# Scores of the two attention maps as 64-row products on the two halves of the array, 512 keys at a time

## The chip, the cores and the metric

The kernel runs on one core of a Trainium2 chip. The metric is the device time of one execution in microseconds (us). The median of three runs before the change is 3685.9 us.

## The reference, cut to what matters

One decoder layer is computed for a prompt of 1024 tokens and for eight samples of four new tokens each. Its mixer A is differential attention: each of its 4 heads has two maps of width 64 and one value of width 128.

```python
s = jnp.einsum('bqhmd,bkhmd->bmhqk', q, k) * (HEAD_DIM ** -0.5)
s = s - alibi_slopes(A_HEADS)[:, None, None] * dist     # causal mask: -1e30
p = jax.nn.softmax(s, axis=-1)
w = p[:, 0] - lam * p[:, 1]
o = jnp.einsum('bhqk,bkhe->bqhe', w, va)
```

Mixer B is a windowed attention over 8 heads of width 64, with softmax weights that the kernel gets from one softmax per head with a fixed additive table. After the mixers come an output projection and a layer of experts, which the change does not touch.

## The kernel before

The program runs in phases with a barrier between them: the input projection, then attend_both, then the sample half of mixer B, the routing, and the experts. The change lies in attend_both alone. That phase does two things side by side: the attention of the prompt for both mixers, and the attention of the samples in mixer A over their paged cache.

The prompt is worked off in eight units. A unit is one head of A with its two maps, or a pair of heads of B; either way it has 128 rows of queries and of keys, 64 for each of two maps. A unit has eight row tiles of 128 queries, in the order 7, 0, 6, 1, 5, 2, 4, 3. Row tile i needs its (i + 1) * 128 first keys, so long tiles (640 to 1024 keys) and short tiles (128 to 512 keys) alternate. There are 64 tiles n: 32 of A, then 32 of B. In step n, the same loop also takes one chunk of four cache pages: past_scores and the bias of chunk n, transpose_past of chunk n-8, past_values of chunk n-9. Every engine has its order written out by hand:

- TensorE, in step n: the scores of map 0 of tile n+1 (call it S0, line 669), the transposes of the first two groups of tile n (T, line 682), the scores of map 1 of tile n+1 (S1), any other transposes, past_values (line 743), weigh_values of tile n (W, line 693), transpose_past (line 724), past_scores (line 705).
- VectorE: bias_scores of both maps of tile n+1 (line 799: adds the table, writes the negated scores to SBUF and finds the minimum), combine of tile n+1 (lines 808 to 816; in A it makes the weighted difference of the two maps), output of tile n, bias_past of chunk n (line 837), take_max in each eighth step.
- ScalarE: the exponentials of map 0 of tile n+1 (exps, line 923), take_weights_T of the first two groups of tile n (line 932: copies the transposed weights from PSUM, which W waits for), the exponentials of map 1 of tile n+1, any other take_weights_T, in each eighth step past_exps (line 938: one exponential over 4100 columns), take_past_T.

S0 and S1 use all 128 rows of the array. The query tile q has a copy for each map, in which the 64 rows of the other map are zero; GpSimd clears these rows at the start of the phase (line 648), and the first loads wait for it (semaphore zeroed). Both maps' scores go to the same two PSUM banks, 0 and 1, so S1 waits until bias_scores of map 0 is done. In A the transposes of tile n wait for combine of tile n. In B they wait for the exponentials, and there are twice as many.

Of the kernel before, what the change touches and what calls it, by code (L numbers as in the profile page):

```python
# [16 lines left out]
P = 128  # L17
# [11 lines left out]
HD = 64  # L29
# [426 lines left out]
def attend_both(nc, io, sems, ident, bank, neg_lam):  # L456

    with ExitStack() as ctx:
        def sb(name, shape, dt=F32):
            return ctx.enter_context(nc.sbuf_tensor(f"{name}_ps", shape, dt))  # L460

        def sem(name):
            return sems(f"{name}_ps")
# [19 lines left out]
        def groups(n):  # L483
            return -(-(row_tile(n) + 1) // 4)

        group_before = [0]
        for n in range(N):
# [4 lines left out]

        q = [sb(f"q{u}", [P, 2, SEQ]) for u in range(2)]
        k = [sb(f"k{u}", [P, SEQ]) for u in range(2)]
# [3 lines left out]
        wT = sb("weights_T", [P, 2, QT, P])  # L498
        neg_max = sb("neg_max", [P, 2, 2])
        den = sb("den", [P, 4, 2])  # L500
        rden = sb("rden", [P, 4, 2])
        r2 = sb("r2", [P, 2])
        o = sb("o", [P, OUT, P])
        gate = sb("gate", [P, 2 * N + CHUNKS + DB])

# [23 lines left out]
        loaded = [sem(f"unit_loaded{u}") for u in range(2)]  # L529
        zeroed = sem("zeroed")  # L530
        s_in_psum = sem("s_in_psum")
# [38 lines left out]
        def _(sp):  # L570
            def load_unit(t):
                buf, unit = t % 2, t % UNITS
                a = t < UNITS
                first_q, first_k = (0, 4) if a else (8, 12)
                rows = io["va"] if a else io["vb"]
                for m in range(2):
                    half = slice(m * HD, (m + 1) * HD)
                    sp.dma_start(q[buf][half, m, :], io["qkT"][first_q + unit, half, 0:SEQ]).then_inc(loaded[buf], 16)
                sp.dma_start(k[buf][:, :], io["qkT"][first_k + unit, :, 0:SEQ]).then_inc(loaded[buf], 16)
                if a:  # L580
                    sp.dma_start(strip[buf][:, 0, :], io["strips"][unit, :, :]).then_inc(loaded[buf], 16)
                else:
                    sp.dma_start(strip[buf][:, :, :],
                                 io["strips"][4 + 2 * unit:6 + 2 * unit, :, :].rearrange("m p c -> p m c")).then_inc(loaded[buf], 16)
                sp.dma_start(v[buf][:, :, :],
                             rows[0:SEQ, unit * P:(unit + 1) * P].rearrange("(j p) e -> p j e", p=P)).then_inc(loaded[buf], 16)
# [17 lines left out]
            sp.dma_start(pages[:, :], io["page_table"]).then_inc(pages_loaded, 16)  # L604
            sp.wait_ge(zeroed, 4)
            load_unit(0)
# [20 lines left out]
        def _(pool):  # L627
# [17 lines left out]

            for buf in range(2):
                for m in range(2):
                    nc.gpsimd.memset(q[buf][(1 - m) * HD:(2 - m) * HD, m, :], 0.0).then_inc(zeroed, 1)
            pool.wait_ge(pages_loaded, 16)
# [11 lines left out]
        def _(pe):  # L661
            def scores(n, m):
                buf, i = n // QT % 2, row_tile(n)
                if n % QT == 0 and m == 0:
                    pe.wait_ge(loaded[buf], 80 * (n // QT // 2 + 1))
                since(pe, s_biased, 2 * n + m)
                for c in range(0, (i + 1) * P, 512):
                    width = min(512, (i + 1) * P - c)
                    ins = nc.tensor.matmul(bank[:, c // 512, 0:width], q[buf][:, m, i * P:(i + 1) * P],
                                           k[buf][:, c:c + width], start=True, stop=True)  # L670
                ins.then_inc(s_in_psum, 1)

# [86 lines left out]

            scores(0, 0)  # L760
            scores(0, 1)
            pe.wait_ge(consts_loaded, 64)
            for n in range(CHUNKS + 10):
                t, s = n // C_A, n % C_A
                tile = n < N
                every = maps(n) * groups(n) if tile else 0
                if n + 1 < N:
                    scores(n + 1, 0)
                for x in range(min(2, every)):
                    transpose_group(n, x)  # L770
                if n + 1 < N:
                    scores(n + 1, 1)
                for x in range(2, every):
                    transpose_group(n, x)
                if 0 <= n - 9 < CHUNKS:
                    past_values(n - 9)
                if s == 1 and t > 1:
                    fold(t - 2)
                if s == 1 and 1 <= t <= DB:
                    transpose_new(t - 1)  # L780
                if s == 3 and t < DB:
                    new_scores(t)
                if tile:
                    weigh_values(n)
                if 0 <= n - C_A < CHUNKS:
                    transpose_past(n - C_A)
                if n < CHUNKS:
                    past_scores(n)

        @block.vector  # L790
        def _(dve):
            def bias_scores(n, m):
                buf, L = n // QT % 2, (row_tile(n) + 1) * P
                dve.wait_ge(s_in_psum, 2 * n + m + 1)
                if n % QT == 0:
                    dve.wait_ge(loaded[buf], 80 * (n // QT // 2 + 1))
                since(dve, wT_in_psum, group_before[n - 1] if n else 0)
                nc.vector.memset(gate[:, 2 * n + m:2 * n + m + 1], 0.0)
                nc.vector.tensor_tensor_reduce(
                    e[:, n % 2, m, 0:L], bank[:, 0:2, :].rearrange("p b c -> p (b c)")[:, 0:L],  # L800
                    strip[buf][:, m % maps(n), SEQ - L:SEQ], -1.0, 3e38, ALU.add, ALU.min,
                    neg_max[:, n % 2, m:m + 1]).then_inc(s_biased, 1)

# [27 lines left out]
            def bias_past(m):  # L831
# [3 lines left out]
                at = slice(c * 4 * P, (c + 1) * 4 * P)  # L835
                nc.vector.memset(gate[:, 2 * N + m:2 * N + m + 1], 0.0)
                nc.vector.tensor_tensor_reduce(es[:, at], bank[:, 5, :], bias[:, at], -1.0, 3e38, ALU.add, ALU.min,
                                               mins[:, c:c + 1]).then_inc(biased, 1)

            def bias_new(t):  # L840
                dve.wait_ge(new_scored, t + 1)
                since(dve, e_new_transposed, t)
                at = slice(KEYS, KEYS + DQ)
                nc.vector.memset(gate[:, 2 * N + CHUNKS + t:2 * N + CHUNKS + t + 1], 0.0)
                nc.vector.tensor_tensor_reduce(es[:, at], bank[:, 5, 0:DQ], bias[:, at], -1.0, 3e38, ALU.add, ALU.min,
# [41 lines left out]
            dve.wait_ge(setup, 11)  # L887
            bias_scores(0, 0)
            bias_scores(0, 1)
            combine(0)  # L890
            new_keys(0)
            dve.wait_ge(bias_loaded, 16)
            for n in range(CHUNKS + 10):
                t, s = n // C_A, n % C_A
                if n + 1 < N:
                    bias_scores(n + 1, 0)
                    bias_scores(n + 1, 1)
                if s == 1 and 1 <= t <= DB:
# [19 lines left out]
        def _(act):  # L918
            def exps(n, m):
                L = (row_tile(n) + 1) * P  # L920
                act.wait_ge(s_biased, 2 * n + m + 1)
                since(act, o_ready, n - 3)
# [1552 lines left out]
```

## Time and profile before

| | |
|---|---|
| median of three runs (lowest, highest) | 3685.9 us (3684.55, 3686.02) |
| span of the profiled execution, first to last instruction | 3683.9 us |
| median of the runs less that span | 2.0 us |
| attend_both, its tiles | about 370 to 920 us of the span |
| in the page: TensorE busy | 3206.2 us, 87% |
| VectorE busy | 2776.0 us, 75% |
| ScalarE busy | 1194.5 us, 32% |

A run's time holds a little more than the span between the first and the last instruction. Busy time is the union of an engine's instructions; matmuls are pipelined and their ends are modelled, so the starts of neighbouring ones tell more than their durations. Shares are averages over phases with different limits, so the phase of the change is read by itself.

### The profile page before, as it was taken

Reading aid. Unit: us, or ns where it says so; the run is one execution under the profiler, and the core shown is the slowest. Engines: PE = TensorE matmul, PEld = TensorE weight load, DVE = VectorE, ACT = ScalarE, POOL = GpSimd, SP = SyncE. Lnnn points to the kernel's source line nnn. Section 1 sums busy time; section 2 is a strip of 40 time slices with the busy share of each in tenths; the row PEclk is TensorE's granted clock in tenths of the full one; section 3 lists DMA queues with packets and bytes.
Section 4 is the critical chain, followed back from the end, with each engine's and each line's share of the span. In section 5 each row is a group of like instructions: output and inputs, shape, how many; then the busy total and the mean of one; then the engine's idle time right before and its main releaser. Section 6 shows DMA issues by size and latency. Waiting matters only on the chain. (4 is left out here: it accounts for less than half of the span.)

```text
span 3683.9 us, 63681 instructions
## 1 busy us (share of the span) xinstructions
PE 3206.2 (87%) x22587; PEld 2843.2 (77%) x22587; DVE 2776.0 (75%) x6688; ACT 1194.5 (32%) x2269; POOL 1217.5 (33%) x1214
## 2 busy tenths in 40 slices
PE   7999588999367778647579999999999999999998
PEld 5777355666135556547479999999999999999998
DVE  6553455333124889899679999999999999999998
ACT  5443244444122322259622222222122122222221
POOL 0000122222120000000055565555655565555554
PEclk9999799999678888879889999999999999999999
DMA  4322789887676655307799999999999999999997
GB/s 146 117 66 73 254 275 335 274 297 240 240 265 208 205 194 212 120 26 220 214 365 356 330 343 349 330 348 354 332 344 341 344 348 337 342 348 327 348 342 274
DMA packets 405555, 993.05 MB, mean 270 GB/s; under 512 B 37938, under 2 KB 165908, under 8 KB 404052
## 3 DMA queue, kind: packets, MB, share of 16 engines
q0 software_dynamic: 150048, 595.57, 44.8%
q1 hardware_dynamic: 252932, 383.53, 30.2%
q10 hardware_dynamic: 2368, 11.54, 0.8%
q8 instruction: 87, 1.43, 0.2%
q14 instruction: 120, 0.98, 0.1%
HBM read 911.56 MB, written 146.44 MB: 287 GB/s over the span
## 5 line engine op out<-in xcount | busy, mean ns | idle before, releaser
L2118 PE MATMUL banks<-x_hi,u_hi 128*128 128x320 f32 x2048 | 634.1, 310 | 52.6 <-DVE x_lo L2207 52.6
L2131 PE MATMUL banks<-coef_hi,v_hi 128*128 128x320 f32 x2048 | 633.7, 309 | 6.9 <-issue 6.0
L2118 PE MATMUL banks<-x_lo,u_hi 128*128 128x320 f32 x2048 | 633.9, 310 | 0.0
L2118 PE MATMUL banks<-x_hi,u_lo 128*128 128x320 f32 x2048 | 633.8, 309 | 0.0
L2131 PE MATMUL banks<-coef_lo,v_hi 128*128 128x320 f32 x2048 | 633.5, 309 | 0.0
L2131 PE MATMUL banks<-coef_hi,v_lo 128*128 128x320 f32 x2048 | 633.4, 309 | 0.0
L2079 POOL DMA_INDIRECT uv_row<-in_v_rows,expert_tok x384 | 477.6, 1244 | 385.4 <-DVE y_tok L2261 335.1
L2079 POOL DMA_INDIRECT uv_row<-in_u_rows,expert_tok x384 | 462.9, 1205 | 347.7 <-DVE dots L2235 295.9
L2261 DVE SCALAR_TENSOR_TENSOR y_tok<-uv_row,share,y_tok 128x1024 f32<-128x1024 f32 x415 | 530.3, 1278 | 0.7
L2235 DVE CUSTOM_DVE_ANT_0 uv_row<-uv_row,x_tok 128x1024 f32<-128x1024 f32 x416 | 506.2, 1218 | 0.0
L2118 PEld LDWEIGHTS banks<-x_hi,u_hi 128*128 128x128 f32 x2048 | 385.3, 188 | 52.8 <-DVE x_lo L2207 52.8
L2175 ACT CAST coef_hi<-gelu 128x640 fp32r<-128x640 f32 x128 | 93.4, 729 | 985.4 <-DVE gelu L2224 985.4
L2131 PEld LDWEIGHTS banks<-coef_hi,v_hi 128*128 128x128 f32 x2048 | 385.0, 188 | 7.3 <-issue 7.3
L2118 PEld LDWEIGHTS banks<-x_lo,u_hi 128*128 128x128 f32 x2048 | 385.4, 188 | 0.0
L2118 PEld LDWEIGHTS banks<-x_hi,u_lo 128*128 128x128 f32 x2048 | 385.3, 188 | 0.0
L2131 PEld LDWEIGHTS banks<-coef_lo,v_hi 128*128 128x128 f32 x2048 | 385.0, 188 | 0.0
L2131 PEld LDWEIGHTS banks<-coef_hi,v_lo 128*128 128x128 f32 x2048 | 384.9, 188 | 0.0
L2278 DVE TENSOR_TENSOR y_T<-y_T,banks 128x320 f32<-128x320 f32 x512 | 249.7, 488 | 90.8 <-PE banks L2131 48.2
L635 POOL DMA_DIRECT2D values_ps<-in_cache_v x256 | 138.7, 542 | 427.6 <-issue 419.2
L1847 PE MATMUL banks<-gated_i,onehot_i 128*128 128x128 f32 x1280 | 163.6, 282 | 90.4 <-DVE gated_i L1835 50.7
L1847 PEld LDWEIGHTS banks<-gated_i,onehot_i 128*128 128x128 f32 x1280 | 151.2, 194 | 103.0 <-issue 103.0
L2201 ACT ACTIVATE gelu<-banks 128x320 f32<-128x320 f32 x256 | 111.1, 434 | 349.6 <-PE banks L2118 345.1
(256 smaller groups left out, 5408.2 us busy)
## 6 DMA issues: line engine op xcount, KB each, us to landing
keys_ps<-in_cache_k SPq DMA_DIRECT2D x256, 256.0 KB, 4.8
values_ps<-in_cache_v POOLq DMA_DIRECT2D x256, 256.0 KB, 4.6
uv_raw<-in_u SPq DMA_DIRECT2D x128, 512.0 KB, 7.5
uv_raw<-in_v SPq DMA_DIRECT2D x128, 512.0 KB, 7.6
scratch_gates<-stage SPq DMA_DIRECT2D x10, 4096.0 KB, 23.6
gates<-scratch_gates SPq DMA_DIRECT2D x128, 320.0 KB, 6.4
out_win_k_out<-in_state_k POOLq DMA_DIRECT2D x8, 4088.0 KB, 15.1
out_win_v_out<-in_state_v POOLq DMA_DIRECT2D x8, 4088.0 KB, 26.5
```

The source lines that it names most:

```text
L635: pool.dma_start(vbuf[r][:, i, :], io["cache_v"][ds(page, 1), :, :].rearrange("a p c -> (a p) c")).then_inc(v_loaded[r], 16)
L1847: ins = nc.tensor.matmul(bank[:, 2 * (g % 4) + j // 4, (j % 4) * P:(j % 4 + 1) * P], row1[g % RING][:, j, :], row2[g % RING][:, j, :], sta ...
L2079: pool.indirect_dma_start(out=rows[n % ROWS][:, :], out_offset=None, in_=io["u_rows" if kind == "u" else "v_rows"], in_offset=bass.Indirec ...
L2118: ins = nc.tensor.matmul(bank[:, 2 * r + c, 0:CH], u[r][a][:, k * P:(k + 1) * P], x2[b][:, k, c * CH:(c + 1) * CH], start=(k == 0 and a == b),
L2131: ins = nc.tensor.matmul(bank[:, 4 + n % 4, 0:CH], v[j][a][:, k * P:(k + 1) * P], coef[j][b][:, c * CH:(c + 1) * CH], start=(j == 0 and a ...
L2175: nc.scalar.copy(coef[i % BLK][0][:, :], w[i % 2][:, :]).then_inc(coef_hi, 1)
L2201: nc.scalar.activation(w[i % 2][:, c * CH:(c + 1) * CH], bank[:, 2 * (i % 2) + c, 0:CH], ACT.Gelu).then_inc(gelu_done, 1)
L2235: nc.vector.tensor_tensor_reduce(rows[n % ROWS][:, :], rows[n % ROWS][:, :], x_tok[q % 2][:, :], 1.0, 0.0, ALU.mult, ALU.add, dots[:, grp ...
L2261: nc.vector.scalar_tensor_tensor(out, row, by, out, ALU.mult, ALU.add).then_inc(unit_done, 1)
L2278: nc.vector.tensor_tensor(out, out, bank[:, 4 + n % 4, 0:CH], ALU.add).then_inc(y_added, 1)
```

## The change

The two maps' products are made side by side. Map 0 has rows 0 to 63 of the query and key tiles and writes PSUM bank 0; map 1 has rows 64 to 127 and writes bank 1. Each product has at most 512 keys. A tile of more than 512 keys is done in two parts c: the second part uses the same two banks and waits until bias_scores of both maps of the first part is done. The minimum of the first part is kept in neg_max_left and handed to the second as the starting value. The exponentials of a map wait for the minimum of its last part. The query tile has no zeros and no second copy any more, and is loaded by one DMA in place of two.

On TensorE, S0 becomes the pair of part 0; S1 becomes the pair of part 1, and falls away where tile n+1 has at most 512 keys.

```diff
+        def part(n, c):
+            return c * 512, min((c + 1) * 512, (row_tile(n) + 1) * P)
+        part_before = [0]
+        for n in range(N):
+            part_before.append(part_before[-1] + groups(n))
-        q = [sb(f"q{u}", [P, 2, SEQ]) for u in range(2)]
+        q = [sb(f"q{u}", [P, SEQ]) for u in range(2)]
+        neg_max_left = sb("neg_max_left", [P, 2, 2])
...
-                for m in range(2):
-                    half = slice(m * HD, (m + 1) * HD)
-                    sp.dma_start(q[buf][half, m, :], io["qkT"][first_q + unit, half, 0:SEQ]).then_inc(loaded[buf], 16)
+                sp.dma_start(q[buf][:, :], io["qkT"][first_q + unit, :, 0:SEQ]).then_inc(loaded[buf], 16)
...
-            sp.wait_ge(zeroed, 4)
...
-            for buf in range(2):
-                for m in range(2):
-                    nc.gpsimd.memset(q[buf][(1 - m) * HD:(2 - m) * HD, m, :], 0.0).then_inc(zeroed, 1)
...
-            def scores(n, m):
+            def scores(n, c):
...
-                since(pe, s_biased, 2 * n + m)
-                for c in range(0, (i + 1) * P, 512):
-                    width = min(512, (i + 1) * P - c)
-                    ins = nc.tensor.matmul(bank[:, c // 512, 0:width], q[buf][:, m, i * P:(i + 1) * P],
-                                           k[buf][:, c:c + width], start=True, stop=True)
-                ins.then_inc(s_in_psum, 1)
+                since(pe, s_biased, 2 * (part_before[n] + c))
+                first, end = part(n, c)
+                for m in range(2):
+                    half = slice(m * HD, (m + 1) * HD)
+                    nc.tensor.matmul(bank[:, m, 0:end - first], q[buf][half, i * P:(i + 1) * P],
+                                     k[buf][half, first:end], start=True, stop=True).then_inc(s_in_psum, 1)
...
-                if n + 1 < N:
+                if n + 1 < N and groups(n + 1) > 1:
                     scores(n + 1, 1)
...
-            def bias_scores(n, m):
+            def bias_scores(n, c):
...
+                for m in range(2):
+                    dve.wait_ge(s_in_psum, 2 * (part_before[n] + c) + m + 1)
+                    last = c == groups(n) - 1
+                    if c:
+                        dve.wait_ge(s_biased, 2 * part_before[n] + m + 1)
+                    at = 4 * n + 2 * c + m
+                    nc.vector.memset(gate[:, at:at + 1], 0.0)
+                    nc.vector.tensor_tensor_reduce(
+                        e[:, n % 2, m, first:end], bank[:, m, 0:end - first],
+                        strip[buf][:, m % maps(n), shift + first:shift + end], -1.0,
+                        neg_max_left[:, n % 2, m:m + 1] if c else 3e38, ALU.add, ALU.min,
+                        (neg_max if last else neg_max_left)[:, n % 2, m:m + 1]).then_inc(s_biased, 1)
...
-                act.wait_ge(s_biased, 2 * n + m + 1)
+                act.wait_ge(s_biased, 2 * part_before[n + 1] - 1 + m)
```

## Rows read from the trace of the kernel before

**Rows 1.** Windows: busy us of PE, PEld, DVE, ACT, POOL; granted clock; DMA share; GB/s.

```profile
370.00:386.00 16.00, 0.00 (x0) 0.00 (x0) 0.91 (x1) 0.00 (x0) 3.78 (x4) 0.50 0.91 272
...
470.00:640.00 170.00, 149.13 (x1452) 88.55 (x1453) 92.38 (x334) 70.98 (x151) 50.83 (x93) 1.00 0.93 318
640.00:920.00 280.00, 262.06 (x2590) 176.21 (x2589) 96.02 (x415) 125.11 (x269) 72.94 (x136) 1.00 0.82 273
```

**Rows 2.** Timeline of TensorE, last unit of A: start us, length us, line, tiles.

```profile
622.28 1.35 PE L669 MATMUL banks<-k_ps,q_ps 128*128 128x512 f32 x4
...
624.56 1.35 PE L669 MATMUL banks<-k_ps,q_ps 128*128 128x512 f32 x4 [0.60 <-DVE neg_max_ps L799]
...
626.85 0.94 PE L693 MATMUL banks<-v_ps,weights_T_ps 128*128 128x128 f32 x6
...
629.14 1.12 PE L669 MATMUL banks<-k_ps,q_ps 128*128 128x512 f32 x2
...
633.20 1.38 PE L693 MATMUL banks<-v_ps,weights_T_ps 128*128 128x128 f32 x10
635.94 1.98 PE L669 MATMUL banks<-k_ps,q_ps 128*128 128x512 f32 x4
...
639.25 1.98 PE L669 MATMUL banks<-k_ps,q_ps 128*128 128x512 f32 x4 [0.89 <-DVE neg_max_ps L799]
...
642.18 1.16 PE L693 MATMUL banks<-v_ps,weights_T_ps 128*128 128x128 f32 x8
644.70 0.49 PE L669 MATMUL banks<-k_ps,q_ps 128*128 128x128 f32 x2
```

**Rows 3.** Timeline of the step that starts at 622.28, rows of other lines.

```profile
623.67 0.82 DVE L799 CUSTOM_DVE_ANT_0 exps_ps<-banks,strip_ps 128x640 f32<-128x640 f32 x1 [0.55 <-issue]
...
624.54 0.83 ACT L923 ACTIVATE exps_ps<-exps_ps,neg_max_ps 128x640 f32<-128x640 f32 x1 [2.56 <-DVE neg_max_ps L799]
...
625.37 0.46 ACT L932 COPY weights_T_ps<-banks 128x384 f32<-128x384 f32 x1
...
626.81 0.83 ACT L923 ACTIVATE exps_ps<-exps_ps,neg_max_ps 128x640 f32<-128x640 f32 x1 [0.99 <-DVE neg_max_ps L799]
...
628.15 1.07 PE L705 MATMUL banks<-keys_ps,q_blocks_all_ps 128*32 128x512 f32 x8
...
628.75 0.89 DVE L816 SCALAR_TENSOR_TENSOR exps_ps<-exps_ps,rden_ps 128x640 f32<-128x640 f32 x1
```

**Rows 4.** Groups by line and shape, whole execution: busy us, mean ns.

```profile
L932 ACT COPY weights_T_ps<-banks 128x512 f32<-128x512 f32 x72 | 39.6, 570 | 1.7 <-PE banks L682 1.7
...
L799 DVE CUSTOM_DVE_ANT_0 exps_ps<-banks,strip_ps 128x1024 f32<-128x1024 f32 x16 | 19.5, 1220 | 24.5 <-issue 24.5
L923 ACT ACTIVATE exps_ps<-exps_ps,neg_max_ps 128x1024 f32<-128x1024 f32 x16 | 18.4, 1149 | 60.2 <-DVE neg_max_ps L799 60.2
```

**Rows 5.** Timeline of a step that holds the samples' exponentials.

```profile
583.74 1.09 PE L682 MATMUL banks<-ident,exps_ps 128*128 128x128 f32 x8 [1.15 <-DVE exps_ps L816]
...
586.77 3.70 ACT L938 ACTIVATE past_exps_ps<-past_exps_ps,past_neg_max_ps 128x4100 f32<-128x4100 f32 x1
...
590.62 0.66 PE L724 MATMUL banks<-ident,past_exps_ps 128*128 128x128 f32 x4 [1.74 <-ACT past_exps_ps L938]
```

**Rows 6.** Timeline of the phase's start.

```profile
370.17 3.94 POOL L648 MEMSET q_ps<- 64x1024 f32 x4 [305.82 <-POOLq L2329]
...
386.07 3.78 PE L669 MATMUL banks<-k_ps,q_ps 128*128 128x512 f32 x4 [24.84 <-DMA v_ps<-out_va]
...
390.04 1.23 DVE L799 CUSTOM_DVE_ANT_0 exps_ps<-banks,strip_ps 128x1024 f32<-128x1024 f32 x1
```

**Rows 7.** Windows of TensorE alone: busy us (instructions), granted clock, DMA share, GB/s.

```profile
454.82:458.23 3.41, 1.01 (x10) 1.00 0.05 10
458.23:465.06 6.83, 6.04 (x26) 0.50 0.49 162
...
587.94:591.35 3.41, 1.67 (x17) 1.00 0.98 338
```

More of the change, by code:

```diff
@@ L503, in attend_both @@
         o = sb("o", [P, OUT, P])
-        gate = sb("gate", [P, 2 * N + CHUNKS + DB])
+        gate = sb("gate", [P, 4 * N + CHUNKS + DB])
         kbuf = [sb(f"keys{r}", [P, 4, 4, P]) for r in range(R)]
@@ L529, in attend_both @@
         loaded = [sem(f"unit_loaded{u}") for u in range(2)]
-        zeroed = sem("zeroed")
         s_in_psum = sem("s_in_psum")
@@ L661, in _ @@
         def _(pe):
-            def scores(n, m):
+            def scores(n, c):
                 buf, i = n // QT % 2, row_tile(n)
-                if n % QT == 0 and m == 0:
-                    pe.wait_ge(loaded[buf], 80 * (n // QT // 2 + 1))
-                since(pe, s_biased, 2 * n + m)
-                for c in range(0, (i + 1) * P, 512):
-                    width = min(512, (i + 1) * P - c)
-                    ins = nc.tensor.matmul(bank[:, c // 512, 0:width], q[buf][:, m, i * P:(i + 1) * P],
-                                           k[buf][:, c:c + width], start=True, stop=True)
-                ins.then_inc(s_in_psum, 1)
+                if n % QT == 0 and c == 0:
+                    pe.wait_ge(loaded[buf], 64 * (n // QT // 2 + 1))
+                since(pe, s_biased, 2 * (part_before[n] + c))
[4 more added lines that the diff above has]
+                                     k[buf][half, first:end], start=True, stop=True).then_inc(s_in_psum, 1)
             def transpose_group(n, x):
@@ L758, in fold @@
                 ins.then_inc(folded, 1)
-            scores(0, 0)
-            scores(0, 1)
+            for c in range(groups(0)):
+                scores(0, c)
             pe.wait_ge(consts_loaded, 64)
@@ L791, in _ @@
         def _(dve):
-            def bias_scores(n, m):
-                buf, L = n // QT % 2, (row_tile(n) + 1) * P
-                dve.wait_ge(s_in_psum, 2 * n + m + 1)
+            def bias_scores(n, c):
+                buf = n // QT % 2
+                first, end = part(n, c)
+                shift = SEQ - (row_tile(n) + 1) * P
                 if n % QT == 0:
-                    dve.wait_ge(loaded[buf], 80 * (n // QT // 2 + 1))
+                    dve.wait_ge(loaded[buf], 64 * (n // QT // 2 + 1))
                 since(dve, wT_in_psum, group_before[n - 1] if n else 0)
[L798 to L802, printed above, removed]
+                for m in range(2):
[10 more added lines that the diff above has]
+                        (neg_max if last else neg_max_left)[:, n % 2, m:m + 1]).then_inc(s_biased, 1)
             def combine(n):
@@ L835, in bias_past @@
                 at = slice(c * 4 * P, (c + 1) * 4 * P)
-                nc.vector.memset(gate[:, 2 * N + m:2 * N + m + 1], 0.0)
+                nc.vector.memset(gate[:, 4 * N + m:4 * N + m + 1], 0.0)
                 nc.vector.tensor_tensor_reduce(es[:, at], bank[:, 5, :], bias[:, at], -1.0, 3e38, ALU.add, ALU.min,
@@ L843, in bias_new @@
                 at = slice(KEYS, KEYS + DQ)
-                nc.vector.memset(gate[:, 2 * N + CHUNKS + t:2 * N + CHUNKS + t + 1], 0.0)
+                nc.vector.memset(gate[:, 4 * N + CHUNKS + t:4 * N + CHUNKS + t + 1], 0.0)
                 nc.vector.tensor_tensor_reduce(es[:, at], bank[:, 5, 0:DQ], bias[:, at], -1.0, 3e38, ALU.add, ALU.min,
@@ L887, in _ @@
             dve.wait_ge(setup, 11)
-            bias_scores(0, 0)
-            bias_scores(0, 1)
+            for c in range(groups(0)):
+                bias_scores(0, c)
             combine(0)
@@ L895, in _ @@
                 if n + 1 < N:
-                    bias_scores(n + 1, 0)
-                    bias_scores(n + 1, 1)
+                    for c in range(groups(n + 1)):
+                        bias_scores(n + 1, c)
                 if s == 1 and 1 <= t <= DB:
```

## The prediction

> **What bounds the kernel now.** Only attend_both changes, so I read its windows first [rows 1]. From 470 to 640 us, where the tiles are A's, TensorE is busy for 149.1 of 170 us, VectorE for 92.4, ScalarE for 71.0. From 640 to 920, the tiles of B, TensorE has 262.1 of 280. The DMA engines are busy for 0.93 and 0.82, so transfers are close behind in A and no more than that. TensorE looks like the bound; the question is what ends the waits inside a step. So I read its timeline [rows 2]: the reader is to see where S0, S1 and W start. In the step from 622.28 (tile n has 384 keys, tile n+1 has 640) S1 starts 2.28 us after S0, having waited 0.60, and W starts 4.57 after S0. In the step from 635.94 (n+1 has 1024 keys) they are 3.31 and 6.24. Then the other engines in the first of these steps [rows 3]: bias_scores of map 0 starts 1.39 after S0 and takes 0.82, exps starts 0.05 behind it and takes 0.83, the copy that W needs (line 932) starts when exps is done, at 625.37, and ends at 625.83. This is the row to keep: ScalarE takes tile n's transposes only behind the exponentials of tile n+1. Before, they were done 1.02 us ahead of W, so TensorE's own work set W. After, it need not be so.
>
> **TensorE's time.** The two steps give the price of a score column. S1 starts behind S0's columns, a delay, and the bias: 3.31 against 2.28 us for 1024 against 640 keys, with biases of 1.22 [rows 4] and 0.82. So 384 columns take 1.03 - 0.40 = 0.63 us, 1.64 ns each; 512 take 0.84. The delay from the last column to the bias is 1.39 - 1.05 = 0.34. A unit has 4608 columns for each map: 7.6 us a map. If the two halves run at the same time, eight units shed 8 * 7.6 = 60 us of TensorE's work. No row shows 64-row products. The nearest is past_scores [rows 3]: eight records of 512 columns, four 32-column strips with two passes each, and the next scores start 0.99 us later (628.15 to 629.14), against 3.4 for four products in series. So strips of columns overlap in fp32, and I take that strips of rows do; the other bound is no overlap.
>
> The Trainium skill says that small products on different 32-row strips run concurrently (TensorE: Matmul & The Clock Gate, Part 3). No run here shows it for rows; by that page the pair takes 0.84 us, by the lower bound 1.68.
>
> **Steps with a long tile ahead.** With starts counted from the pair of part 0: columns 0.84, delay 0.34, two biases of 512 columns in a row at 0.69 each (between 0.82 at 640 and 1.22 at 1024 a column is 1.04 ns), 0.06 to the release: part 1 starts at 2.62, wherever tile n+1 has over 512 keys. For 640 keys, part 1 has 128: columns 0.21, delay 0.34, bias 0.29, 0.05, exps 0.83, copy 0.46, release 0.1. W can start at 4.9; before it was 4.57. A loss of 0.3. For 1024 keys part 1 has 512: 2.62 + 0.84 + 0.34 + 0.69 + 0.05 + 1.15 + 0.57 [rows 4] + 0.1 = 6.36 against 6.24, a loss of 0.1. For 768 likewise 0.1. TensorE saves 0.8 to 1.7 us of columns in each of these and waits them away in front of W. With 896 keys the step also folds a sample's rows, which kept W late; there 0.5 is gained, until transpose_past waits for a copy behind the second exps.
>
> **Steps with a short tile ahead.** Here S1 and its wait fall away. In A, T waits for combine. For the 640-key tile: exps of map 0 end at 4.34, copy 4.80, exps of map 1 5.63; combine ended 2.00 behind that (627.64 to 629.64, [rows 3]): T can start at 7.7. Its first step lasted 6.86 [rows 2] and now 7.15, so T is ready 0.55 into the next step, before the pair (0.84) is through. ScalarE then sets W: 0.84 + 0.34 + 0.69 + 0.05 + 0.72 (exps of 512, between 0.83 at 640 and 1.15 at 1024) + copies of 512 and 128 columns, 0.57 and some 0.25, + 0.1 = 3.6, against 633.20 - 629.14 = 4.06. Gain 0.5. The same sums give 0.45 with 384 keys ahead and 0.2 with 256. With 128 keys ahead comes the 1024-key tile: T at 583.74 waited for combine, then copies, exps and the 3.70 us exponential of the samples follow one another, and transpose_past waits for that until 590.62 [rows 5]. The 1024-key tile's chain up to combine was 3.31 + 1.68 + 0.34 + 1.22 + 0.05 + 1.15 = 7.75; now it is 2.62 + 0.84 + 0.34 + 0.69 + 0.05 + 1.15 + 0.57 + 1.15 = 7.41, both maps' exps running one behind the other. Of these 0.35 the step before has lost 0.1, so this one gains 0.45.
>
> A unit of A: -0.1 + 0.45 + 0.5 + 0.2 - 0.1 + 0.45 - 0.3 + 0.5 = 1.6 us. Three units give 4.8. The first has no sample values yet, so it waits for the chains up to combine alone; these change by 0.35, 0.5, 0.1 and -0.2 for its long tiles: 0.8.
>
> **B.** T needs no combine. In a long tile's step, the transposes of map 1 wait for the copies of map 0's, which stand behind exps of n+1, map 0; those need the first bias alone, no earlier than now. Nothing gained, nothing lost. The other steps give +0.4 (896 ahead), -0.3 (640), -0.1, -0.1: none over the unit. So the 30 us of columns shed in B are worth nothing.
>
> **Start.** The clearing takes 3.94 us from 370.17, and the loads wait for it; the scores start at 386.07 and the first bias at 390.04 [rows 6]. The DMA engines have 0.91 over that window [rows 1], most of it with the table that ScalarE loads meanwhile. The loads would start 3.5 us earlier, which bounds the gain from above; if the DMA engines set the end, only the 0.09 of 16 us in which they idle can be won, 1.4. I take 1.7, near the second, as 0.91 is near one. SP's queue has one load fewer per unit, which hides behind a unit's 60 us.
>
> **Added work.** 32 long tiles have two more biases each; the second part's constant is in neg_max_left rather than in the instruction, which no row shows: 0 to 0.06 us each in these chains. TensorE changes from half to full rows and back: rows show 0.99 - 0.84 = 0.15 us behind past_scores' strips. Some 95 such changes are new, 14 us on the path; I take 0, because T waits for combine, or the second part for the bias, or W for the copies, longer than that.
>
> The Trainium skill says that a change of tiling mode drains TensorE (TensorEngine Tiling (Array Packing), Key Properties); the 0.15 agrees. By it alone, without the cover, the sum would be 14 us worse.
>
> **Sum.** 4.8 + 0.8 + 0 + 1.7 = 7.3 us. The profiled execution's span is 3683.9 and would be 3676.6; the median of the runs lies 2.0 above it, so 3685.9 - 7.3 = 3678.6.
>
> **Rivals.** (1) The shed columns come back in full: 3685.9 - 60 - 1.7 = 3624. For it speaks TensorE's 94% in B, against it the ScalarE order. A middle case, in which releases are quicker than reckoned and 15 us or more are saved, belongs here. Chance 0.08. (2) The halves don't overlap. The second bias starts at 1.68 + 0.34, so part 1 is 0.15 later; long-tile gains shrink to about half. A comes to 1, B to -3, the start to 1.2: 3687. Chance 0.14. (3) Transfers become A's bound: at 0.93 there is room for 7%, and I ask for 3%. If it closes, the start alone remains: 3684. Chance 0.10. (4) TensorE's clock falls, and the change loses. The clock went from its full 2.4 to 1.2 GHz at 458.23 for 6.83 us, just behind a stretch with TensorE busy for 1.01 of 3.41 us; behind one with 1.67 at 588 it stayed [rows 7]. Shed columns and longer waits thin the steps at units' ends, above all between W and transpose_past, where the wait of 1.74 grows. Each half-speed stretch costs up to 3.4 us. Five of them, 17 us, turn the sum; one at each of seven unit boundaries gives 3685.9 - 7.3 + 23.8 = 3702. Against: some of that time TensorE waits anyway, and B's W is long. Chance 0.10; a single stretch is within the forecast's own range.
>
> **Numbers.** The forecast has 0.58, own range 3673 to 3683: 0.06 us on each of some 60 steps in a chain is 4 us either way, the start 2, a stretch of clock 3. About 0.2% (7.4 us) is what a measurement of this kernel tells from no change, and the forecast lies at that edge: of its 0.58, 0.37 count as faster and 0.21 as same. With rival 1, faster has 0.45; same has 0.21 + 0.13 + 0.10 + 0.02 = 0.46, slower 0.09. The range takes in rivals 2 and 3, and the cheap side of 1: 3669 to 3688.
>
> **What the trace would show.** The pair's records start together and part 1 starts about 2.6 after them. W starts behind a ScalarE copy in steps with a long tile ahead, as late as before. TensorE's busy time in 640 to 920 falls by tens of us and the stretch hardly gets shorter. A unit of A takes 1.6 us less, one of B as much as now. The first bias comes near 388. I am wrong if W follows past_values without a wait, if the second half starts when the first ends, or if the clock column shows new stretches at half.

## The result and the profile after

The change makes the kernel slower: a median of 3699.13 us in 5 runs (3694.91 to 3706.6) against 3685.9, a ratio of 1.0037 with a 95% interval of 1.0024 to 1.005. The forecast was 3678.6 with a range to 3688; of the cases weighed there, rival 4 (3702 us, the clock falls) came nearest, with a chance of 0.10. The profiled execution took 3697.13 us, its span is 3695.6 (before 3683.9), its mean clock 0.942 (before 0.947).

First the windows of after, with the columns of [rows 1].

```profile
370.00:386.00 16.00, 1.19 (x4) 0.51 (x4) 1.32 (x4) 0.00 (x0) 0.00 (x0) 0.50 0.80 272
470.00:640.00 170.00, 132.48 (x1455) 77.76 (x1453) 98.04 (x404) 68.56 (x150) 51.31 (x93) 0.97 0.91 317
640.00:920.00 280.00, 231.05 (x2447) 155.18 (x2448) 97.97 (x490) 118.83 (x256) 68.66 (x128) 0.97 0.79 265
```

TensorE has shed 17 us of busy time in the second window and 31 in the third, and the work in them did not get through sooner. Two columns tell where it went. TensorE is busy for 83% of the third window where it was busy for 94%, so it waits. And the granted clock is 0.97 in both, where [rows 1] has 1.00.

Next the step with 640 keys ahead, which answers to [rows 2, 3]: start, length, engine, line, tiles, and in brackets the idle time before and what ended it.

```profile
623.50 1.13 PE L671 MATMUL banks<-k_ps,q_ps 64*128 64x512 f32 x4
...
624.56 0.55 PE L683 MATMUL banks<-ident,exps_ps 128*128 128x128 f32 x3
624.76 0.06 DVE L806 MEMSET gate_ps<- 128x1 f32 x1 [0.42 <-PE banks L671]
624.81 0.69 DVE L807 CUSTOM_DVE_ANT_0 exps_ps<-banks,strip_ps 128x512 f32<-128x512 f32 x1
...
625.43 0.69 DVE L807 CUSTOM_DVE_ANT_0 exps_ps<-banks,strip_ps 128x512 f32<-128x512 f32 x1
...
626.18 0.49 PE L671 MATMUL banks<-k_ps,q_ps 64*128 64x128 f32 x4 [1.06 <-DVE neg_max_left_ps L807]
...
626.83 0.35 DVE L807 CUSTOM_DVE_ANT_0 exps_ps<-banks,strip_ps,neg_max_left_ps 128x128 f32<-128x128 f32 x1
...
627.23 0.83 ACT L932 ACTIVATE exps_ps<-exps_ps,neg_max_ps 128x640 f32<-128x640 f32 x1 [4.03 <-DVE neg_max_ps L807]
...
628.05 0.46 ACT L941 COPY weights_T_ps<-banks 128x384 f32<-128x384 f32 x1
...
628.65 0.91 PE L694 MATMUL banks<-v_ps,weights_T_ps 128*128 128x128 f32 x6 [0.97 <-ACT weights_T_ps L941]
```

Each product leaves two records. Four records of 512 columns, both maps', take 1.13 us, where two of one map took 1.12 [rows 2]: the halves do run at the same time (the two products of a pair start 7 ns apart). The Trainium skill says that products on different row strips overlap, some 4 ns apart (TensorE: Matmul & The Clock Gate, Part 3, The mechanism). The trace agrees that they overlap, with 7 ns between the starts. But read on to the last row. W (line 694) starts 5.15 us after the pair, having waited 0.97 us for ScalarE's copy; before it started at 4.57 [rows 2], and here I had reckoned 4.9.

The waits of 470 to 900 us name the place (us in total, times, longest): a line that no wait of before answers to, since there W followed past_values without one.

```profile
PE banks L694 <- ACT weights_T_ps L941: 32.5, 33, 1.9
```

Last, the clock, as in [rows 7]: its two levels are 2.4 GHz (1.00 in the windows) and 1.2 GHz (0.50). Two windows of TensorE in the last step of a unit of B:

```profile
712.12:715.54 3.42, 1.51 (x37) 1.00 0.89 303
715.54:722.36 6.82, 6.82 (x33) 0.50 0.50 161
```

W has just waited 1.91 us, its longest wait, TensorE has been busy for 1.51 of 3.42 us, and then runs for 6.82 us at 1.2 GHz. From 386 us to the last tile such stretches add up to 63.3 us in after and to 24.4 in before (the sum of the trace's half-speed stretches). Twelve begin in that phase, at 364.0 (41.0 us long), 411.8, 425.4, 439.1, 456.1, 466.4, 476.6, 521.0, 582.4, 715.5, 790.6 and 865.7; before had four, the last at 458.2.

**Where the time went.** I take the first product of past_scores as the mark of each tile, and compare when after and before reach it. At tile 7, the end of the first unit, after is 2.14 us behind; at tile 31, the end of A, 1.82; at tile 63, 14.15. (At the end of the span, behind later phases that the change doesn't touch, it is 11.7.) So A's other three units gain 0.3 us together, and B's four lose 12.3, where I had 4.8 gained and nothing lost. The steps themselves, from mark to mark, in us; the columns behind "before" are differences from it. Each is from a unit in which no half-speed stretch falls into that step; a dash stands where there is none. The kernels e6 to e9 are described below.

| Keys ahead | A: before | forecast | after | e6 | e4 | e8 | B: before | forecast | after | e6 | e8 | e9 |
|---|---|---|---|---|---|---|---|---|---|---|---|---|
| 128 | 10.10 | -0.45 | - | -0.58 | +0.88 | +0.66 | 10.03 | 0 | 0.00 | 0.00 | 0.00 | -0.23 |
| 896 | 8.89 | -0.5 | -0.32 | - | -0.47 | -0.73 | 8.89 | -0.4 | -0.16 | -0.43 | -0.74 | -0.74 |
| 256 | 6.66 | -0.2 | -0.23 | -0.23 | -0.16 | -0.21 | 9.05 | 0 | +0.12 | 0.00 | 0.00 | -0.33 |
| 768 | 7.23 | +0.1 | +0.31 | +0.05 | -0.80 | -0.94 | 7.63 | +0.1 | +0.31 | +0.04 | -0.94 | -0.93 |
| 384 | 7.30 | -0.45 | -0.53 | -0.49 | +0.26 | +0.13 | 8.92 | 0 | +0.14 | 0.00 | 0.00 | -0.55 |
| 640 | 6.86 | +0.3 | +0.56 | +0.29 | -0.46 | -0.60 | 7.48 | +0.3 | +0.56 | +0.30 | -0.59 | -0.59 |
| 512 | 6.80 | -0.5 | -0.45 | -0.59 | -0.07 | -0.19 | 8.82 | 0 | +0.13 | 0.00 | 0.00 | -0.79 |
| 1024 | 8.76 | +0.1 | +0.49 | +0.08 | -1.46 | -1.63 | 9.61 | +0.1 | - | - | -1.63 | -1.63 |

In after every step of A with 128 keys ahead has a half-speed stretch in it; the kernel e1 below, whose other steps are after's, has -0.49 there at full clock. With that a unit of A gains 0.7 us at full clock, where the forecast had 1.6, and a unit of B loses 1.6 (with the +0.49 that the step before a 1024-key tile shows in A), where it had 0.1. B's four units have 5.9 us of this (the last has no such tile ahead of it); the other 6.4 of their 12.3 are left for the clock.

### The profile page after: what moved, and what is told of

The parts are those of the page before. It is cut to its first block and busy times, and to the rows that moved or that the text cites. A ratio compares the mean times of both kernels' runs of the same rounds, so it can differ in the third digit from the quotient of the medians.

```text
span 3695.6 us, 63869 instructions
## 1 busy us (share of the span) xinstructions
PE 3162.3 (86%) x22587; PEld 2811.0 (76%) x22587; DVE 2788.8 (75%) x6880; ACT 1191.0 (32%) x2269; POOL 1211.9 (33%) x1210
```

## The experiments

Four kernels ran beside one another in each of three sets, with the kernel before beside them: 3685.63 us in the first set (e1 to e4), 3685.07 in the second (e5 to e8), 3685.67 in the third (e9 to e12). Each was timed in five rounds, 5 to 11 runs. The edits are of after, unless said otherwise; after's own 3699.13 us was measured beside a before of 3685.9.

**e1: something to do while W waits.** Is part of the loss the clock?

```diff
+                if tile and n % QT == QT - 1:
+                    pe.wait_ge(o_ready, n)
+                    for _ in range(3 if n < C_A else 2):
+                        nc.tensor.matmul(bank[:, 7, P:512], ident, k[n // QT % 2][:, 0:384], start=True, stop=True)
                 if tile:
                     weigh_values(n)
```

> The changed kernel with two or three products of 384 columns (0.64 us each at full clock) put on TensorE in front of the weighing of values, in the last step of each unit; their result is never read. TensorE only stands idle there (1.91 us) waiting for ScalarE's copy. Theory (TensorE's clock falls behind the idle stretch at each unit's end): the half-speed stretches at 521, 582, 715, 791 and 866 us go, and some 7 us of the 13 lost come back: near 3692. Rival (the chain through the biases and ScalarE alone loses the time): no change, 3699, or slower by the added work.

Measured: 3695.63 us (3691.63 to 3700.89), ratio 1.0028 (1.0017 to 1.0039). The windows of 470 to 640 and 640 to 920 have this clock:

```profile
470.00:640.00 170.00, 134.45 (x1462) 79.42 (x1462) 96.53 (x398) 68.54 (x150) 50.98 (x93) 0.98 0.92 319
640.00:920.00 280.00, 235.50 (x2489) 156.35 (x2487) 100.16 (x501) 119.77 (x259) 70.79 (x132) 0.99 0.81 268
```

The stretches at 521, 582, 715, 791 and 866 us are gone, though TensorE was given more to do; a unit ahead of the end (tile 55) the kernel is 5.35 us behind before, where after is 12.34. New stretches of 3.4 us at 502.4 and of 6.8 us at 912.1 give part of it back. The profiled execution, of 3691.78 us, is one of the kernel's fastest; in the medians 3.5 us are left of the 7, and the two kernels' runs overlap (after's lowest is 3694.91). So the trace shows that part of the loss is the clock that falls behind W's wait, and the times can't say how much. The rest, some 10 us, isn't these stretches.

**e2: both maps' products over all 128 rows, padded as before, in the new order.** Does the loss come with the 64-row products?

```diff
-                    nc.tensor.matmul(bank[:, m, 0:end - first], q[buf][half, i * P:(i + 1) * P],
-                                     k[buf][half, first:end], start=True, stop=True).then_inc(s_in_psum, 1)
+                    nc.tensor.matmul(bank[:, m, 0:end - first], q[buf][:, m, i * P:(i + 1) * P],
+                                     k[buf][:, first:end], start=True, stop=True).then_inc(s_in_psum, 1)
```

(The tile of queries, its clearing and its loads are before's.)

> The changed kernel with the zero-padded queries and 128-row products of before, in the new order: both maps, 512 keys at a time. Nothing overlaps on TensorE. Theory (the order with two more biases loses, and idle TensorE costs clock): part 1 starts 0.15 to 0.3 us later than in the changed kernel, but TensorE is busier and keeps its clock, so 3690 to 3697, slower than before. Rival (64-row products themselves are what loses): about 3686, like the kernel before.

Measured: 3696.03 us (3691.95 to 3700.03), ratio 1.0028 (1.0019 to 1.0038). The steps with a long tile ahead take 0.1 us more than after's, and B's others again 0.12 to 0.14 more than before's. Half-speed stretches add up to 33.9 us. So in this order of work the columns that TensorE sheds are worth nothing: doing without the overlap costs no time, and TensorE, which works through the same waits with more to do, keeps its clock longer (after has 63.3 us at half). The 0.13 us belongs to the parts, not to the halves.

**e3: one signal for a pair.** What makes the first bias late? It starts 1.31 us after the pair (0.85 of products and 0.46), where I had 0.84 + 0.34.

```diff
...
+                ins.then_inc(s_in_psum, 1)
...
-                    dve.wait_ge(s_in_psum, 2 * (part_before[n] + c) + m + 1)
+                    if m == 0:
+                        dve.wait_ge(s_in_psum, part_before[n] + c + 1)
```

> The changed kernel with one semaphore step for a pair of products, on the second, in place of one for each. The first bias starts 1.31 us after the pair of 512 keys in the changed kernel, 0.13 more than 0.84 + 0.34. Theory A (the two steps delay the release): it starts at 1.18 to 1.25 and units get 1 to 1.5 us shorter, near 3690. Theory B (the delay belongs to 64-row products, or to the wait's place on VectorE): 1.31 stays, and the time is within 2 us of 3699.

Measured: 3700.63 us (3696.59 to 3706.0), ratio 1.0039 (1.0025 to 1.0053). At full clock the steps are after's to within 0.06 us (one, in the second unit, takes 0.4 more), and the memset ahead of the bias still starts 1.28 us behind the pair (626.32 against 625.04). The theory that the second signal makes the bias late is wrong. The Trainium skill has some 26 ns for each signal of a packed tile (TensorE: Matmul & The Clock Gate, Part 3, The cost: per-tile semaphore tail). The trace agrees: the second of two signals comes 1.179 us after a pair of 512 keys, the single one 1.153. But the first bias waits for the first signal alone, which came at 1.137, so the steps gain nothing.

**e4: ScalarE copies tile n's transposes first**, in steps with more than 512 keys ahead; in the others the order stays, since T waits for combine there.

```diff
-                if n + 1 < N:
+                long_next = n + 1 < N and row_tile(n + 1) >= 4
+                if n + 1 < N and not long_next:
                     exps(n + 1, 0)
                 for x in range(min(2, every)):
                     take_weights_T(n, x)
+                if long_next:
+                    exps(n + 1, 0)
                 if n + 1 < N:
                     exps(n + 1, 1)
```

> The changed kernel with ScalarE's order turned in steps with a long tile ahead: the copies of tile n's transposes come before the exponentials of tile n+1. Theory (TensorE's shed time is lost in front of the weighing of values, which waits for these copies): that wait of 0.97 to 1.91 us goes; steps of B with a long tile ahead get 0.5 to 1.5 us shorter, 2 to 4 us a unit of B; in A the difference comes back partly as a wait for combine. 3680 to 3692. Rival (the waits only move on to the next step): 3699 within 3 us.

Measured: 3670.07 us (3664.55 to 3670.86), ratio 0.9954 (0.994 to 0.9967), 29 us less than after. The 640-ahead step of e4 (the same tiles as above):

```profile
618.89 1.13 PE L671 MATMUL banks<-k_ps,q_ps 64*128 64x512 f32 x4
...
620.59 0.48 ACT L941 COPY weights_T_ps<-banks 128x384 f32<-128x384 f32 x1 [2.00 <-PE banks L683]
...
622.61 0.83 ACT L932 ACTIVATE exps_ps<-exps_ps,neg_max_ps 128x640 f32<-128x640 f32 x1 [1.54 <-DVE neg_max_ps L807]
...
623.00 0.94 PE L694 MATMUL banks<-v_ps,weights_T_ps 128*128 128x128 f32 x6
```

The copy is done 1.5 us before the exponentials start, and W starts 4.11 us after the pair, with no wait. The waits of 470 to 900 us:

```profile
PE banks L694 <- ACT weights_T_ps L941: 9.0, 10, 1.2
```

From 32.5 us to 9.0. With e5 below, where the same order gains nothing, this shows that the place of the copies was what kept the shed columns from being worth anything. In the tiles behind 470 us one half-speed stretch is left (522.7) of after's six.

**e5: the same order in the kernel before** (e4's lines in before). Is the order a gain by itself?

> The kernel before with the turned ScalarE order of the earlier run (copies ahead of the exponentials where a long tile is next). Theory (the turned order pays only because the changed kernel shed TensorE's work): before, the copies were done 1 us ahead of the weighing, which TensorE's own products held up, so nothing moves: 3684 to 3688. Rival (the turned order is worth its 29 us in any kernel, and the halves add nothing): 3665 to 3675.

Measured: 3685.12 us, ratio 1.0001 (0.9992 to 1.001), and its steps at full clock are those of before to within 0.01 us. There TensorE's own columns set W, so the copies' place costs nothing.

**e6: VectorE's wait for the scores put first.** In after, bias_scores waits for the transposes to be read (and, at a unit's start, for the loads) ahead of the scores; in before the scores came first. In the step of [rows 3] the memset ahead of the bias starts 0.06 us behind the scores' signal (signal at 623.642, memset at 623.699), and the separate wait instruction in front of it is the one for the transposes. In after the wait for the scores shows as an instruction of its own in front of the memset: signal at 624.641, wait at 624.668, memset at 624.765.

```diff
-                since(dve, wT_in_psum, group_before[n - 1] if n else 0)
                 for m in range(2):
                     dve.wait_ge(s_in_psum, 2 * (part_before[n] + c) + m + 1)
+                    if m == 0:
+                        since(dve, wT_in_psum, group_before[n - 1] if n else 0)
```

(The wait for the loads moves with it.)

> The changed kernel with the wait for the scores put ahead of VectorE's other waits in front of a bias, as in the kernel before. In the trace of the changed kernel that wait stands by itself and the memset behind it carries another one; before, the memset carried it. Theory (the 0.1 us between the signal and the memset is a second wait instruction): the first bias starts 1.18 to 1.22 us after the pair of 512 in place of 1.30, steps with a long tile ahead get 0.15 to 0.2 shorter, others of B 0.1: 1 us a unit, 8 us in all, near 3691. Rival (the delay comes from the pair's two products): 1.30 stays, 3699 within 2 us.

Measured: 3681.25 us (3677.94 to 3690.46), ratio 0.9993 (0.9984 to 1.0002): 17.9 us less than after, for a wait that has moved by a line. The same step again, in e6:

```profile
619.69 1.13 PE L671 MATMUL banks<-k_ps,q_ps 64*128 64x512 f32 x4
...
620.86 0.69 DVE L808 CUSTOM_DVE_ANT_0 exps_ps<-banks,strip_ps 128x512 f32<-128x512 f32 x1 [0.33 <-issue]
...
622.23 0.49 PE L671 MATMUL banks<-k_ps,q_ps 64*128 64x128 f32 x4 [0.93 <-DVE neg_max_left_ps L808]
...
622.76 0.35 DVE L808 CUSTOM_DVE_ANT_0 exps_ps<-banks,strip_ps,neg_max_left_ps 128x128 f32<-128x128 f32 x1 [0.59 <-issue]
...
624.58 0.91 PE L694 MATMUL banks<-v_ps,weights_T_ps 128*128 128x128 f32 x6 [0.85 <-ACT weights_T_ps L942]
```

The first bias starts 1.17 us after the pair (forecast 1.18) and W at 4.89 (forecast 4.9). In the table, B's +0.13 is 0.00, and the steps are the forecast's to within 0.15 us. Stretches at half speed are still there (55.1 us), and with them B still loses 3.8 us in the profiled execution.

**e7: before's order, 64-row products.** One map after the other, each on its half of the rows, without padding. I expected no cost.

```diff
-                    ins = nc.tensor.matmul(bank[:, c // 512, 0:width], q[buf][:, m, i * P:(i + 1) * P],
-                                           k[buf][:, c:c + width], start=True, stop=True)
+                    half = slice(m * HD, (m + 1) * HD)
+                    ins = nc.tensor.matmul(bank[:, c // 512, 0:width], q[buf][half, i * P:(i + 1) * P],
+                                           k[buf][half, c:c + width], start=True, stop=True)
```

(An edit of before.)

> The kernel before with 64-row products and queries without padding, but its own order: all keys of map 0, then all of map 1 behind the first bias. One part of the change alone; nothing overlaps. Theory (the halves cost nothing by themselves and only the missing clearing shows): steps as before, the first unit about 1 us earlier, 3683 to 3686. Rival (half-filled rows count as less activity and lower TensorE's clock): half-speed stretches in the tiles and 3690 or more.

Measured: 3698.72 us (3693.88 to 3699.82), ratio 1.0036 (1.0023 to 1.005): as slow as after; my theory fell and the rival held. The timeline of TensorE in the 640-ahead step of e7 is that of [rows 2], 2.27 us from S0 to S1 and 4.56 to W:

```profile
630.27 1.34 PE L663 MATMUL banks<-k_ps,q_ps 64*128 64x512 f32 x4
...
632.54 1.34 PE L663 MATMUL banks<-k_ps,q_ps 64*128 64x512 f32 x4 [0.45 <-DVE neg_max_ps L793]
...
634.83 0.94 PE L687 MATMUL banks<-v_ps,weights_T_ps 128*128 128x128 f32 x6
```

From tile 10 on all steps are those of before to within 0.02 us, except where the clock falls and in three steps right behind such a stretch (20, 26 and 28). It falls in twelve stretches, 72.8 us together. Two windows of TensorE:

```profile
663.60:667.00 3.40, 2.57 (x9) 1.00 0.68 236
667.00:670.40 3.40, 3.40 (x39) 0.50 0.70 188
```

TensorE is busy for 2.57 of 3.40 us here, most of it with 64-row products, and falls to 1.2 GHz; in before it kept 2.4 GHz behind a stretch with 1.67 us of 3.41 [rows 7]. Here products on half the rows, as long as those on all of them, did less to keep the clock up. Step 41 alone takes 11.80 instead of 8.89 us, with a stretch of 6.8 us in it. The phase's start shows the same: all eight kernels with 64-row products that have nothing ahead of their scores reach 2.4 GHz between 402.4 and 405.7 us, in pairs or in turn, and the five with padded rows between 389.1 and 394.1, though map 0's first scores take 3.78 us at half speed in e7 and in before alike. This isn't yet the case of after, whose two halves work at the same time; but it shows that busy time alone doesn't tell what the clock will do.

**e8: e4 and e6 together** (the lines of both).

> The changed kernel with both the turned ScalarE order and the scores' wait first. Theory (the two lie on different parts of the chain and add up where VectorE and ScalarE set the step): long tiles' steps of B lose the 0.13 each, first exponentials in A come 0.2 earlier; 2 to 6 us below the turned order alone: 3664 to 3668. Rival (TensorE is the bound once the copies come first): 3670 within 1.5 us.

Measured: 3658.67 us (3657.24 to 3659.74), ratio 0.9929 (0.9916 to 0.9943), 40 us less than after, and its tiles behind 470 us have no stretch at half speed. So in B products in pairs on the two halves don't by themselves lower the clock: TensorE is busy for less of B here than in e7 (240.87 us of 280 against 266.75), and keeps 2.4 GHz.

**e9: in B all of tile n's copies ahead of both exponentials**, on top of e8. **e10: the same order in the kernel before.**

```diff
+                takes_first = long_next or not is_a(n)
...
-                for x in range(min(2, every)):
+                for x in range(min(2, every) if is_a(n) else every):
...
```

> The kernel of the run before with both edits (copies first where a long tile is next, scores' wait first), and in B all copies of tile n ahead of the exponentials of tile n+1 in every step. Theory (in B's steps with a short tile ahead, the transposes of map 1 wait for the copies of map 0, which stand behind an exponential): that wait of 0.9 to 1.6 us goes, about 0.9 us in four steps of each of four units: 12 to 15 us below 3658.7, near 3645. Rival (the exponentials, now last, hold up the next tile's transposes): 3658 to 3664.

> The kernel before with the same order of copies and exponentials as the run above. Theory (there TensorE's products of map 1 fill most of that wait, 0.25 to 0.6 us being left): 4 to 8 us faster than before, 3678 to 3681. Rival (the order and not the halves brings the whole gain): 3645 to 3660.

Measured: e9 3650.77 us (3650.14 to 3658.03), ratio 0.9915 (0.9901 to 0.9928), the fastest of all, 35 us below before; e10 3678.29 (3675.3 to 3680.25), ratio 0.998 (0.9971 to 0.9989). In e9 the steps of B with a short tile ahead gain 0.2 to 0.8 us. Over e8 it is 8 us, less than expected. The windows of e9:

```profile
470.00:640.00 170.00, 137.32 (x1573) 83.50 (x1572) 99.50 (x423) 75.93 (x165) 53.82 (x97) 0.99 0.94 335
640.00:920.00 280.00, 245.31 (x2797) 166.79 (x2796) 98.76 (x499) 128.71 (x267) 84.72 (x158) 0.99 0.84 285
```

TensorE is at 88% of B and 81% of A, so waits remain that I didn't follow.

**e11: 70 products ahead of the first scores**, on top of e8, to have the clock up at the start.

```diff
+            for _ in range(70):
+                nc.tensor.matmul(bank[:, 7, P:2 * P], ident, ident, start=True, stop=True)
             for c in range(groups(0)):
```

> The kernel with both edits, and 70 products of 128 columns (0.21 us each at half clock, 15 us) on TensorE at the phase's start, while it waits for the first loads; never read. Theory (the first unit loses to the clock, which is at half until 402 us in that kernel): full clock from the first scores on, the first tile 2 to 4 us earlier: 3655 to 3657. Rival (the first unit waits for VectorE and ScalarE whatever the clock): 3658.7 within 1.5 us, or later by what the added work holds up.

Measured: 3659.48 us (3658.11 to 3663.67), no gain over e8. The clock is up at 372.9 us and falls again at 393.4, for 10.2 us, in the first unit's waits. But the added products last until 387.0, and the scores start at 386.97 us, where e8 had them at 383.84; so the run doesn't tell what a clock that is up would be worth by itself.

**e12: e8 with padded products over all rows** (e2's lines in e8). What is the overlap worth once the order lets it?

> The kernel with both edits, but with zero-padded queries and 128-row products, nothing overlapping on TensorE. Theory (once the copies come first, TensorE's time sets W in steps with a long tile ahead, so the halves' overlap is what pays): 0.6 to 1.5 us lost in each such step of B, part of it in A: 3670 to 3682. Rival (the order alone pays, and full rows keep the clock up): 3655 to 3662.

Measured: 3674.12 us (3672.07 to 3676.38), ratio 0.997 (0.9958 to 0.9983), 15.5 us more than e8. Here are B's windows, e8's first and e12's under it in a fence of its own:

```profile
640.00:920.00 280.00, 240.87 (x2740) 164.22 (x2743) 98.84 (x499) 126.92 (x265) 82.59 (x154) 0.99 0.83 278
```

```profile
640.00:920.00 280.00, 260.27 (x2620) 178.48 (x2618) 102.53 (x511) 128.75 (x269) 77.06 (x144) 1.00 0.82 277
```

With full rows the step in front of a 1024-key tile gains 0.53 us instead of 1.63. So the overlap pays, by some 15 us, where it paid nothing in after's order (e2); 1.1 of them are there at the end of the first unit, with the clearing's part in it.

## Why the prediction was wrong

**What held.** The halves overlap (1.13 us for both maps). The row that I asked the reader to keep, ScalarE's copies behind the exponentials of n+1, decided the case: W waits for them in steps with a long tile ahead, the shed columns are waited away (32.5 us from 470 to 900), and undoing that order alone gives 29 us (e4). Part 1 starts 2.68 us after the pair, forecast 2.62. That transfers bind (rival 3) is out: e9 moves 335 GB/s in A, where after moves 317, so they had room. Rival 2 is out with the overlap, rival 1 with W's wait. That the changes between half and full rows cost nothing on the path held too: the transposes start 1.27 us behind S0 in e7's step and 1.18 in before's, and the step is as long.

**The step "delay 0.34" was mis-sized**: 0.46 was measured. I had it from [rows 3], where the memset follows the scores' signal at once. In after another wait stands ahead of the one for the scores, and then the scores' wait costs an instruction of its own, some 0.1 us (0.097 from that wait to the memset). I took the memset's release from before and didn't read the order of the waits in the diff. It is paid in both parts ahead of a long tile (0.12 and 0.10 us), with 0.06 for the second part's constant (0.35 us at 128 columns, where I had 0.29; the prediction had 0 to 0.06 and took 0). Less 0.07 for two biases that follow one another 0.62 us apart, not 0.69, and with 0.04 more from the copy to W, that is the 0.25 us by which W is later than reckoned. It also undoes "Nothing gained, nothing lost" in B: three of its four short-ahead steps, whose first bias I had "no earlier than now", lose 0.12 to 0.14 each. Together, at full clock, 2.8 us in A's last three units and 5.9 in B. e6 shows the cause: with the wait first, every step is within 0.15 us of where the sum had it, B's steps at full clock come out at zero, and the kernel's 3681.25 us lies within the forecast's range.

**The clock was not in the sum**, and rival 4, with a chance of 0.10, should have had more. By what the steps at full clock leave, it costs 6.4 us in B and, net of before's own stretch at 458, 1.7 in A's last three units. Where I had put it, between W and transpose_past, isn't quite the place: it falls behind W's own wait for the copy, at a unit's end. e1 shows that part, by filling that wait. e2 shows it from the other side: full rows through the same waits have 33.9 us at half speed, not 63.3. And my argument against the rival counted busy time, by [rows 7]; e7's products take as long as before's, and it has 72.8 us at half speed, so busy time was the wrong thing to count. What exactly makes after's clock fall in A, where W's waits are shorter, stays open.

**Start and first unit** were to give 1.7 + 0.8 us and stand at -2.14. The scores start at 384.81 us, 1.3 earlier than before (1.7 in the sum), the first bias at 387.64 (forecast near 388), so the start was right. (One reading behind it wasn't: the table that ScalarE loads has 0.37 of the 0.91 of DMA time in that window, not most of it.) But the clock then stays at half until 404.9, where before had it up at 390.0. The clock can do as much alone: e7, in before's order, stands at -4.33 at the same tile. But e5, whose steps at full clock are before's, stands at -0.96 there, and e6 at -0.64, so how the 4.6 us divides between the clock and the parts the runs don't separate.

Counted from tile to tile, the miss of 21.4 us (14.15 lost against 7.3 won) is 8.7 for the wait and the constant, 8.1 for the clock in the steady units, and 4.6 in the first. The two don't add in other kernels: a shorter chain can also remove waits behind which the clock falls. So e6 alone gives 17.9 us over after in the medians and 13.1 at tile 63 of the traces, more than the 8.7 of the wait, e4 29, and both 40.

## What to carry to other kernels

When a stage's bound is relieved, follow the released engine's next wait through the other engines' queues, and look at what stands ahead of the releasing instruction in its own queue; here a few lines of ScalarE's and VectorE's order decided whether the change gains 26 us (e8) or costs 13 (after). Read the order of the waits in front of an instruction as part of the change: one that ends last is cheapest where before had it, and 0.1 us on each part of the scores was worth 18 us, the clock's share included. Where a change leaves TensorE less to do and longer waits, put the clock into the sum, and don't judge it by busy time alone.

## What the runs showed of the hardware

- 64-row products over 640 columns take as long as 128-row ones (e7: 1.34 us for four records, before 1.35), and two on the two halves run at once (7 ns apart). Where they run one after the other, the clock falls more easily: 72.8 us at 1.2 GHz against 24.4, in steps that are otherwise the same (e7). At the phase's start the clock comes up at 402.4 to 405.7 us with 64-row products, at 389.1 to 394.1 with padded rows.
- A change from 64-row to 128-row products delays the transposes by 0.09 us (1.27 against 1.18 us behind S0, e7 against before); in that step a wait covers it.
- A second signal comes 0.04 us behind the first (1.179 against 1.137 us after a pair of 512 keys, after), and 0.026 behind the single one of e3.
- A wait on VectorE that isn't the one carried by the instruction behind it costs about 0.1 us when it is the last to be met (signal to memset 0.12 against 0.06 us; the first bias 1.31 against 1.17 us after the pair).
- A minimum that starts from a value in memory instead of a constant costs 0.06 us more (0.35 us at 128 columns).
